# Head constants at the queries' eviction, four-head splits, earlier distance tables and selected-branch factors on GpSimd in a hybrid retention and sparse-attention layer

## The chip, the cores and the metric

The kernel runs on the 8 cores of one Trainium2 chip. Each core has a TensorE (matmuls; PE in the profile, its weight loads PEld), a VectorE (DVE), a ScalarE (ACT), a GpSimd (POOL) and a SyncE (SP) that here only issues DMAs. The metric is the device time in microseconds of the slowest core; lower is better. Every core computes 128 of the 1024 rows of the output and exchanges nothing with the others: what a row needs of earlier rows, its core computes itself.

## What is computed

One decoder layer, batch 1, 1024 positions, model width 1024, all float32. Two branches read the same projection: retention (8 heads) and a sparse attention with 16 query heads in 2 groups, whose three parts (compressed blocks, selected blocks, a window of 512) each have their own softmax and a sigmoid gate. There are 16 blocks and 16 are selected, so the selected part reads all earlier positions.

```python
h = rms_norm(x, norm_mix_pre[i]); proj = h @ w_in[i]           # split into r_q .. m_g
ret = silu(r_g) * group_norm_heads(retention(r_q, r_k, r_v), ret_gn_g[i])
# attention, per head with slope sl, scale = dk ** -0.5, for each of the parts c, s, w:
s_w = einsum(q, k_win) * scale - sl * (t - pos_w)              # ALiBi
p_w = softmax(where(valid_w, s_w, NEG)); o_w = p_w @ v_win
nsa = g[0] * o_c + g[1] * o_s + g[2] * o_w                     # g = sigmoid(n_g)
mix = (g_a * ret + g_b * nsa) @ w_out[i]; x = x + rms_norm(mix, norm_mix_post[i])
hf = rms_norm(x, norm_ffn_pre[i]); u, v = split(hf @ w_ffn_in[i])
x = x + rms_norm((silu(u) * v) @ w_ffn_out[i], norm_ffn_post[i])
x = x + sigmoid(rms(x) @ w_ple_gate[i]) * (p[i] @ w_ple[i])
```

## The kernel before

Each float32 operand of a matmul is split into a high part (a rounded copy by ScalarE) and a low part (the rest, a subtraction by VectorE), and each product is three matmuls: high by high, high by low, low by high (L306 to L308). Nothing is planned at run time: every engine runs a program written out by hand, and semaphores order them. The phases follow each other on every engine: norm and key sums, own retention with the queries' projection, keys and values, attention, tail.

**The weight stream.** Weights come in units of 128 x 1024. SP loads a unit into one of five stages (L280) once both splits of the unit that was there are made; ScalarE makes w_hi (L287) and VectorE w_lo (L295), up to four units ahead of TensorE.

**Own retention** (0.1 ms to 0.15 ms) projects rv0, rv1, rq and the three query chunks nq0 to nq2, each four units and one PSUM bank. After a chunk ScalarE copies it to nq and scales it by the row's inverse norm (L631). After nq0 ScalarE also copies the transposed keys and queries of the retention (rk_t, rq_t, L636), which VectorE spreads (rq_spread, L665) before it makes the next w_lo; after nq1 VectorE multiplies the retention's scores by a decay matrix (L670).

**Keys and values** ends with the hidden layer of the compression MLP (L1018, L1024), the window keys kw (L943 to L947) and the queries' transposes. A head's query is transposed into PSUM, 4 heads to a bank, and split one head at a time: ScalarE q_hi = bank x QSCALE (L894), VectorE q_lo = bank x QSCALE - q_hi (L957), where QSCALE = -scale / slope of the head. GpSimd makes the low part of the selected keys (ks_split_lo, L843), one group after ScalarE's high part of it (L896). SP waits for the window keys' low parts and then loads the distance tables dwin, dcmp and dsel (L1140), and ret_gn_g (gn_row), into the space of kc and kw.

**Attention** takes the 16 heads in 8 pairs. For a pair TensorE makes four scores: S0 and S1 (window and compressed, heads 0 and 1), S2 and S3 (selected). VectorE's B adds the distances and takes the row minimum (L1256; the distances and slopes do the ALiBi term), ScalarE's X takes the exponential and its row sum (L1206). For the window and compressed parts GpSimd makes gate / sum (L1180, L1183) and scales the compressed part (L1187), ScalarE's Z scales the window part (L1213). For the selected part VectorE's y takes the reciprocal of the sum of one head and multiplies by it and by the gate (L1261, L1264). Then TensorE transposes the probabilities in seven batches t0 to t6 (L1332), ScalarE and VectorE split each (h, L1218; l, L1269), and a0 to a6 multiply by the values (L1344, L1345). t0, t1 and t2 hold only window and compressed blocks; t3 is the first with selected ones and waits for both y. t2 uses the bank that l0 has read. VectorE's g folds the pair's result (L1275). Between these stand three units u of the gate projections in every round; e evicts a finished gate (L1233), and GpSimd turns it into a sigmoid (L1165) and, for two of the three gates, multiplies it into gn_row (L1170). The normed retention output is multiplied into gn_row first (L1192), which e of the first gate waits for. At the end GpSimd makes two products for the tail (L1554, L1556), and TensorE's r and i transpose gn_row and the last gate.

A round of each engine is one string; round r takes capitals for pair r and small letters for pair r-1:

```python
PE_ROUND = "S0 t0 t1 r0 i0 u0 S1 t2 a0 a1 S2 t3 a2 t4 u1 t5 a3 t6 a4 S3 u2 a5 a6".split()
DVE_ROUND = "B0 y0 l0 l1 B1 y1 l2 m0 B2 l3 l4 m1 w0 w1 l5 n0 l6 n1 B3 w2 g0 m2 n2".split()
ACT_ROUND = "h0 h1 w0 X0 h2 e0 X1 h3 h4 o0 w1 w2 h5 e1 h6 o1 X2 Z0 Z1 e2 f0 o2 X3".split()
```

r0, i0, o, m and n run in the last round alone; in the first one only u, S, B, X, Z, w and e run.

## Time and profile before

| | us |
|---|---|
| median of the runs shown | 547.55 (2 runs: 525.61 and 569.48) |
| profiled execution | 527.87 |
| its span, slowest core (core 1) | 526.0 |
| spans of the other cores | 517.3 to 521.9 |
| TensorE busy | 487.3 |
| VectorE busy | 361.0 |
| ScalarE busy | 314.7 |
| GpSimd busy | 64.7 |
| bytes moved | 90.86 MB, mean 173 GB/s |

The span runs from the first to the last instruction of a core; the profiled execution's time is 1.87 us more. All rows are from core 1 unless one says otherwise. In a timeline row the bracket gives the idle time of that engine just before the instruction and what ended it. The granted TensorE clock is at its full level in all the stretches that are spoken of here up to 380 us, and 0.91 on average from 380 to 420.

### The profile page before, as it was taken

The page shows a single profiled execution, that of the slowest core. Times are in us where ns is not written, and L with a number is a line of the kernel's source. Part 1 is how long each engine was busy: PE and PEld are TensorE (multiplying, and loading weights), DVE is VectorE, ACT ScalarE, POOL GpSimd, SP SyncE. Part 2 cuts the span into 40 slices and gives each one's busy share as a digit, 9 for nine tenths or more (in the row PEclk, how much of TensorE's full clock was granted, in tenths as well). Part 3 has the DMA queues.
Part 4 walks back from the last instruction along what each step waited for, and adds up shares of the span by engine and source line. Part 5 has one row for each costly group of instructions (what it writes and reads, how often), then busy time and mean ns, then how long its engine had stood idle before and what let it go on. Part 6 is the DMA issues. An engine that isn't in the chain of part 4 may idle for free.

```text
span 526.0 us, 7056 instructions; the slowest of 8 cores (517.3 to 526.0 us)
## 1 busy us (share of the span) xinstructions
PE 487.3 (93%) x2588; PEld 409.2 (78%) x2588; DVE 361.0 (69%) x535; ACT 314.7 (60%) x492; POOL 64.7 (12%) x74
## 2 busy tenths in 40 slices
PE   1999999999899999999899999999797899999966
PEld 1888788898699888987678888889674688888745
DVE  2711844357834554234789999999986999999876
ACT  4661643356733400114898888888575788878764
POOL 0003000200010000002521500411402600000011
PEclk9999999999999999999999999999997999999989
DMA  8994000487992211002822236941329999999951
GB/s 209 320 327 150 1 1 1 107 297 217 267 293 83 108 40 41 1 1 45 263 97 98 88 122 170 282 184 63 113 69 297 343 329 318 339 330 336 321 196 41
DMA packets 27667, 90.86 MB, mean 173 GB/s; under 512 B 3728, under 2 KB 4368, under 8 KB 27536
## 3 DMA queue, kind: packets, MB, share of 16 engines
q1 hardware_dynamic: 27632, 90.40, 54.3%
q8 instruction: 21, 0.34, 0.2%
q14 instruction: 14, 0.11, 0.1%
HBM read 89.86 MB, written 0.52 MB: 172 GB/s over the span
## 4 chain that ended last, share of the span: by engine, by line
PE 69%; DVE 13%; ACT 8%; DMA 6%; issue 3%; POOL 1%; SPq 0%; DVEq 0%; ACTq 0%; POOLq 0%
PE ps L306 20%; PE ps L308 20%; PE ps L307 19%; DMA stage<-in_weights 4%; DVE w_lo L295 4%; PE ps L1332 3%; ACT w_hi L287 3%; DVE probs_t_lo L1269 2%; PE ps L1344 2%; DVE probs L1256 2%; PE ps L1345 2%; PE ps L1018 1%; DVE probs L1264 1%; DMA x_turned<-in_x_t 1%; ACT probs_t_hi L1218 1%
## 5 line engine op out<-in xcount | busy, mean ns | idle before, releaser
L295 DVE TENSOR_TENSOR w_lo<-stage,w_hi 128x1024 fp32r<-128x1024 f32 (+2 forms) x146 | 179.1, 1255 | 33.4 <-ACT w_hi L287 30.8
L287 ACT ACTIVATE w_hi<-stage 128x1024 fp32r<-128x1024 f32 (+2 forms) x146 | 149.6, 1045 | 76.9 <-PE ps L308 63.5
L306 PE MATMUL ps<-w_hi,h_hi 128*128 128x512 f32 (+3 forms) x176 | 63.6, 361 | 12.6 <-DVE w_lo L295 12.5
L307 PE MATMUL ps<-w_lo,h_hi 128*128 128x512 f32 (+3 forms) x176 | 62.6, 356 | 0.0
L308 PE MATMUL ps<-w_hi,h_lo 128*128 128x512 f32 (+3 forms) x176 | 62.4, 355 | 0.0
L306 PE MATMUL ps<-w_hi,own_t_hi 128*128 128x512 f32 x120 | 49.2, 410 | 4.2 <-DVE w_lo L295 3.1
L308 PE MATMUL ps<-w_hi,own_t_lo 128*128 128x512 f32 x120 | 47.7, 398 | 0.0
L307 PE MATMUL ps<-w_lo,own_t_hi 128*128 128x512 f32 x120 | 47.7, 398 | 0.0
L306 PEld LDWEIGHTS ps<-w_hi,h_hi 128*128 128x128 f32 x176 | 33.7, 192 | 17.2 <-DVE w_lo L295 13.4
L1218 ACT ACTIVATE probs_t_hi<-ps 128x512 fp32r<-128x512 f32 x56 | 32.4, 594 | 16.4 <-PE ps L1345 10.2
L1269 DVE TENSOR_TENSOR probs_t_lo<-ps,probs_t_hi 128x512 fp32r<-128x512 f32 x56 | 37.0, 684 | 3.3 <-ACT probs_t_hi L1218 3.1
L1332 PE MATMUL ps<-ident,probs 128*128 128x128 f32 x224 | 32.7, 274 | 5.5 <-DVE probs_t_lo L1269 4.1
L1206 ACT ACTIVATE probs<-probs,least 128x640 f32<-128x640 f32 (+2 forms) x48 | 36.8, 770 | 1.2 <-DVE least L1256 1.2
L308 PEld LDWEIGHTS ps<-w_hi,h_lo 128*128 128x128 f32 x176 | 33.7, 192 | 4.8
L307 PEld LDWEIGHTS ps<-w_lo,h_hi 128*128 128x128 f32 x176 | 33.8, 192 | 3.7
L306 PE MATMUL ps<-h_hi,w_hi 128*128 128x512 f32 (+2 forms) x96 | 35.3, 367 | 0.0
L308 PE MATMUL ps<-h_hi,w_lo 128*128 128x512 f32 (+2 forms) x96 | 35.2, 367 | 0.0
L307 PE MATMUL ps<-h_lo,w_hi 128*128 128x512 f32 (+2 forms) x96 | 35.2, 366 | 0.0
L306 PEld LDWEIGHTS ps<-w_hi,own_t_hi 128*128 128x128 f32 x120 | 23.2, 193 | 12.1 <-DVE w_lo L295 4.3
L1332 PEld LDWEIGHTS ps<-ident,probs 128*128 128x128 f32 x224 | 25.4, 140 | 9.0 <-issue 4.9
L479 DVE TENSOR_TENSOR x_split_lo<-x_rows,x_split_hi 128x512 fp32r<-128x512 f32 x14 | 9.6, 691 | 28.4 <-ACT x_split_hi L427 28.4
L308 PEld LDWEIGHTS ps<-w_hi,own_t_lo 128*128 128x128 f32 x120 | 23.1, 192 | 5.0
(219 smaller groups left out, 990.8 us busy)
## 6 DMA issues: line engine op xcount, KB each, us to landing
stage<-in_weights SPq DMA_DIRECT2D x140, 512.0 KB, 12.1
x_rows<-in_x SPq DMA_DIRECT2D x8, 512.0 KB, 15.3
x_turned<-in_x_t SPq DMA_DIRECT2D x7, 512.0 KB, 11.7
stage<-in_weights SPq DMA_DIRECT2D x4, 304.0 KB, 5.1
w1k<-in_w_k SPq DMA_DIRECT2D x1, 1152.0 KB, 10.8
stage<-in_weights SPq DMA_DIRECT2D x2, 384.0 KB, 7.5
x_turned<-in_x_t SPq DMA_DIRECT2D x2, 256.0 KB, 6.5
dmat<-in_consts SPq DMA_DIRECT2D x1, 512.0 KB, 5.6
```

Of the source, the lines that this page charges most:

```text
L287: self.nc.scalar.activation(self.hi[u % self.PAIRS][:, 0:self.U.width(u)], self.stage(u), ACT.Copy)\
L295: self.nc.vector.tensor_tensor(self.lo[u % self.PAIRS][:, 0:w], self.stage(u), self.hi[u % self.PAIRS][:, 0:w].bitcast(F32), ALU.subtract)\
L306: nc.tensor.matmul(out, a[0], b[0], start=start, stop=False)
L307: nc.tensor.matmul(out, a[0], b[1], start=False, stop=False)
L308: return nc.tensor.matmul(out, a[1], b[0], start=False, stop=stop)
L1206: m = nc.scalar.activation(e[:, hh, a:a + size], e[:, hh, a:a + size], ACT.Exp, bias=self.least[:, slot, b, hh:hh + 1], scale=-1.0, accum_ ...
L1218: nc.scalar.activation(self.t_hi[:, i % 2, :], K.ps[:, 4 + i % 2, :], ACT.Copy).then_inc(self.high, 1)
L1256: m = nc.vector.tensor_tensor_reduce(e[:, hh, a:a + size], src, d[:], SLOPE[2 * pair + hh], 3e38, ALU.add, ALU.min, self.least[:, slot, b, ...
L1269: nc.vector.tensor_tensor(self.t_lo[:, i % 2, :], K.ps[:, 4 + i % 2, :], self.t_hi[:, i % 2, :].bitcast(F32), ALU.subtract)\
L1332: m = nc.tensor.transpose(K.ps[:, 4 + i % 2, col:col + P], self.E[pair % 2][:, hh, a:a + P], K.ident[:])
L1344: nc.tensor.matmul(self.O, v, self.t_hi[:, i % 2, cols], start=(n == 0 and c == 0), stop=False)
L1345: m = nc.tensor.matmul(self.O, v, self.t_lo[:, i % 2, cols], start=False, stop=(n == NBATCH - 1 and c == 1))
```

## The change

There are four parts.

1. The query chunks are evicted by VectorE instead of ScalarE, and by pieces: each piece is multiplied by the row's inverse norm and, head by head, by QSCALE, which comes as 16 more columns of the constants. The pieces are cut where heads begin and at the chunks' borders: two for nq0 (480 and 32 columns), three for nq1 (64, 384, 64), two for nq2 (32, 480). The step stands behind the w_lo of its chunk and ahead of rq_spread and of the decay product.
2. The splits L894 and L957 then need no factor and take a whole bank, four heads, at a time: 4 instructions each instead of 16.
3. The window keys kw move up by 12.75 KB, into the place of the spent w1k. SP loads the three distance tables as soon as the hidden layer of the key MLP is computed; only ret_gn_g still waits for the window keys.
4. For the selected part GpSimd makes 1 / sum as a power and gate / sum for both heads of a pair at once, after its work on the other two parts. VectorE's y has one multiplication by that weight and no reciprocal, and y0 moves behind l0 and l1. On GpSimd the new wait for the pair's last exponential stands ahead of the next round's sigmoids and products, ahead of L1192 in the first round, and ahead of the last sigmoid and the tail's products after the last.

The semaphores of the transposed x are used again for later DMAs, whose waits then count from 16 (AFTER_X).

```diff
-_PARTS = [("valid", 1), ("xi", RH), ("zeta", PAST * RH), ("ident", P), ("dmat", RH * P),
+_PARTS = [("valid", 1), ("qs", NH), ("xi", RH), ("zeta", PAST * RH), ("ident", P), ("dmat", RH * P),
+    put("qs", np.array(QSCALE)[None, :])
+AFTER_X = 16
@@ OwnRetention
+    PIECES = (((0, 480), (480, 512)), ((512, 576), (576, 960), (960, 1024)), ((1024, 1056), (1056, 1536)))
@@ OwnRetention.scalar
-            else:
-                c = QUERIES.index(name)
-                nc.scalar.activation(K.nq[:, c * HALF:(c + 1) * HALF], K.ps[:, self.NQ_BANK[c], :], ACT.Copy, scale=own)\
-                    .then_inc(K.nq_out, 1)
@@ OwnRetention.vector
+        own, by_head = K.rstd[:, PAST:NT], K.const("qs").unsqueeze(2)
         for name in self.ORDER:
             a, b = units_of(S, name)
             for u in range(a, b):
                 S.split_low(dve, u + S.PAIRS)
+            if name in QUERIES:
+                c = QUERIES.index(name)
+                dve.wait_ge(S.used, b)
+                dve.wait_ge(self.v_out, 2)
+                for a in self.PIECES[c]:
+                    cols, heads = slice(*a), slice(a[0] // DK, -(-a[1] // DK))
+                    n = heads.stop - heads.start
+                    shape = lambda ap: ap.rearrange("p (h d) -> p h d", h=n)
+                    m = nc.vector.scalar_tensor_tensor(
+                        out=shape(K.nq[:, cols]), in0=shape(K.ps[:, self.NQ_BANK[c], a[0] - c * HALF:a[1] - c * HALF]), scalar=own,
+                        in1=by_head[:, heads, :].to_broadcast([P, n, (a[1] - a[0]) // n]), op0=ALU.mult, op1=ALU.mult)
+                m.then_inc(K.nq_out, 1)
@@ KeysAndValues
-        self.kw = K.place("kw", [DK, NG, WKEYS], F32, x)
+        self.kw = K.place("kw", [DK, NG, WKEYS], F32, x + 12.75)
@@ KeysAndValues.scalar
                 act.wait_ge(self.q_turned, b + 1)
-                for j in range(self.HPB):
-                    i = self.HPB * b + j
-                    nc.scalar.activation(K.q_hi[:, i, :], self.q_bank(b)[:, j * P:(j + 1) * P], ACT.Copy, scale=QSCALE[i])\
-                        .then_inc(self.q_high, 1)
+                heads = slice(self.HPB * b, self.HPB * (b + 1))
+                nc.scalar.activation(flat(K.q_hi[:, heads, :]), self.q_bank(b), ACT.Copy).then_inc(self.q_high, 1)
@@ KeysAndValues.vector
-                dve.wait_ge(self.q_high, self.HPB * (b + 1))
-                for j in range(self.HPB):
-                    i = self.HPB * b + j
-                    nc.vector.scalar_tensor_tensor(out=K.q_lo[:, i, :], in0=self.q_bank(b)[:, j * P:(j + 1) * P], scalar=QSCALE[i],
-                                                   in1=K.q_hi[:, i, :].bitcast(F32), op0=ALU.mult, op1=ALU.subtract)\
-                        .then_inc(self.q_low, 1)
+                dve.wait_ge(self.q_high, b + 1)
+                heads = slice(self.HPB * b, self.HPB * (b + 1))
+                nc.vector.tensor_tensor(flat(K.q_lo[:, heads, :]), self.q_bank(b), flat(K.q_hi[:, heads, :]).bitcast(F32), ALU.subtract)\
+                    .then_inc(self.q_low, 1)
@@ Attention
-DVE_ROUND = "B0 y0 l0 l1 B1 y1 l2 m0 B2 l3 l4 m1 w0 w1 l5 n0 l6 n1 B3 w2 g0 m2 n2".split()
+DVE_ROUND = "B0 l0 l1 y0 B1 y1 l2 m0 B2 l3 l4 m1 w0 w1 l5 n0 l6 n1 B3 w2 g0 m2 n2".split()
@@ Attention.sync
-        sp.wait_ge(K.kv_mapped, 2)
-        sp.wait_ge(K.kw_low, 2 * NG)
+        sp.wait_ge(K.cmp_hidden, 1)
         for name, dst, done in (("dwin", self.dwin, self.d_win), ("dcmp", self.dcmp, self.d_win), ("dsel", self.dsel, self.d_sel)):
             a, b = CONST_AT[name]
             sp.dma_start(dst[:], self.A["consts"][:, a:b]).then_inc(done, 16)
+        sp.wait_ge(K.kv_mapped, 2)
+        sp.wait_ge(K.kw_low, 2 * NG)
         sp.dma_start(K.gn_row[:], self.A["ret_gn_g"][0].partition_broadcast(P)).then_inc(self.gn_landed, 16)
@@ Attention.gpsimd, in the loop over the pairs, behind the product L1187
+            pool.wait_ge(self.e_sel, 2 * pair + 2)
+            sel = lambda t: t[:, slot, SEL, :]
+            nc.gpsimd.tensor_tensor(sel(self.inv), sel(self.total), K.power[:, 8:10], ALU.pow).then_inc(self.i_sel, 1)
+            pool.wait_ge(self.i_sel, pair + 1)
+            nc.gpsimd.tensor_tensor(sel(self.weight), sel(self.inv), self.gates[:, SEL, 2 * pair:2 * pair + 2], ALU.mult)\
+                .then_inc(self.w_sel, 1)
@@ Attention.vector, step y
-                dve.wait_ge(self.e_sel, 2 * pair + n + 1)
-                nc.vector.reciprocal(self.inv[:, slot, SEL, n:n + 1], self.total[:, slot, SEL, n:n + 1]).then_inc(self.i_sel, 1)
-                dve.wait_ge(self.i_sel, 2 * pair + n + 1)
+                dve.wait_ge(self.w_sel, pair + 1)
                 sel = e[:, n, E_SEL:E_SEL + SEQ]
-                nc.vector.tensor_scalar(sel, sel, self.inv[:, slot, SEL, n:n + 1],
-                                        self.gates[:, SEL, 2 * pair + n:2 * pair + n + 1], ALU.mult, ALU.mult).then_inc(self.c_sel, 1)
+                nc.vector.tensor_scalar(sel, sel, self.weight[:, slot, SEL, n:n + 1], None, ALU.mult).then_inc(self.c_sel, 1)
```

## Rows read from the trace of the kernel before

**Rows 1.** The page: busy time of the engines, and its costliest group (busy, mean ns, idle before).

```profile
PE 487.3 (93%) x2588; PEld 409.2 (78%) x2588; DVE 361.0 (69%) x535; ACT 314.7 (60%) x492; POOL 64.7 (12%) x74
...
L295 DVE TENSOR_TENSOR w_lo<-stage,w_hi 128x1024 fp32r<-128x1024 f32 (+2 forms) x146 | 179.1, 1255 | 33.4 <-ACT w_hi L287 30.8
```

**Rows 2.** Timelines (start, duration in us, ...), query chunks: ScalarE, VectorE, TensorE.

```profile
133.15 0.67 ACT L631 ACTIVATE nq<-ps,rstd 128x512 f32<-128x512 f32 x1
...
134.83 1.41 DVE L665 COPY rq_spread<-ps 64x512 f32<-64x512 f32 x2 [0.33 <-ACT rq_t L636]
136.27 4.94 DVE L295 TENSOR_TENSOR w_lo<-stage,w_hi 128x1024 fp32r<-128x1024 f32 x4
...
142.44 1.92 DVE L295 TENSOR_TENSOR w_lo<-stage,w_hi 128x1024 fp32r<-128x1024 f32 x2
...
137.55 0.50 PE L306 MATMUL ps<-w_hi,h_hi 128*128 128x512 f32 x1 [1.29 <-DVE w_lo L295]
...
144.90 0.39 PE L306 MATMUL ps<-w_hi,h_hi 128*128 128x512 f32 x1
```

**Rows 3.** Timelines, the split of eight queries on ScalarE and on VectorE.

```profile
244.25 1.41 ACT L894 ACTIVATE nq_split_hi<-ps 96x128 fp32r<-96x128 f32 x8
...
245.03 1.67 DVE L957 SCALAR_TENSOR_TENSOR nq_split_lo<-ps,nq_split_hi 96x128 fp32r<-96x128 f32 x8
```

**Rows 4.** Start of attention: chain of waits; GpSimd's, TensorE's and VectorE's timelines.

```profile
245.36 3.34 DMA d_cmp<-in_consts
...
246.68 4.73 POOL L843 TENSOR_TENSOR ks_split_lo<-ks,ks_split_hi 96x1024 fp32r<-96x1024 f32 x2 [90.92 <-ACT ks_split_hi L896]
...
251.25 0.47 PE L306 MATMUL ps<-kw_hi,nq_split_hi 96*128 96x512 f32 x1 [1.61 <-DVE least L1256]
...
258.93 1.07 PE L1332 MATMUL ps<-ident,probs 128*128 128x128 f32 x8 [0.89 <-ACT probs L1213]
...
252.67 0.82 DVE L1256 CUSTOM_DVE_ANT_0 probs<-ps,d_win 128x640 f32<-128x640 f32 x1 [0.17 <-PE ps L308]
```

**Rows 5.** The same stretch on core 0: VectorE's timeline and GpSimd's.

```profile
246.42 0.81 DVE L1256 CUSTOM_DVE_ANT_0 probs<-ps,d_win 128x640 f32<-128x640 f32 x1
...
247.37 2.57 DVE L295 TENSOR_TENSOR w_lo<-stage,w_hi 128x1024 fp32r<-128x1024 f32 x1
249.87 0.81 DVE L1256 CUSTOM_DVE_ANT_0 probs<-ps,d_win 128x640 f32<-128x640 f32 x1
...
244.10 4.76 POOL L843 TENSOR_TENSOR ks_split_lo<-ks,ks_split_hi 96x1024 fp32r<-96x1024 f32 x2 [90.91 <-ACT ks_split_hi L896]
```

**Rows 6.** Rounds 5 and 8: VectorE, GpSimd and TensorE beside each other.

```profile
332.86 4.77 DVE L295 TENSOR_TENSOR w_lo<-stage,w_hi 128x1024 fp32r<-128x1024 f32 x2
...
333.30 3.25 POOL L1170 TENSOR_TENSOR gn_row<-gn_row,gates 128x1024 f32<-128x1024 f32 x1
...
338.29 0.39 PE L1344 MATMUL ps<-probs_t_hi,v_sel 128*128 128x256 f32 x1 [0.71 <-DVE probs_t_lo L1269]
...
371.75 2.36 POOL L1554 TENSOR_TENSOR x_pre<-x_own,row_ffn_pre 128x1024 f32<-128x1024 f32 x1
...
372.35 2.31 DVE L1264 TENSOR_SCALAR probs<-probs,inv_total,branch_gate 128x1024 f32<-128x1024 f32 x1
```

**Rows 7.** Round 3: TensorE before t2, and y0 on VectorE.

```profile
296.46 0.63 PE L1332 MATMUL ps<-ident,probs 128*128 128x128 f32 x4 [0.64 <-DVE probs_t_lo L1269]
...
294.54 1.18 DVE L1264 TENSOR_SCALAR probs<-probs,inv_total,branch_gate 128x1024 f32<-128x1024 f32 x1
```

**Rows 8.** Round 4: last exponential's end, y1, t3, and GpSimd's power over four columns.

```profile
309.20 0.19 ACT L1206 ACTIVATION_READ_ACCUMULATOR probs<-probs,least 128x1 f32 x1
...
313.37 0.81 DVE L1264 TENSOR_SCALAR probs<-probs,inv_total,branch_gate 128x1024 f32<-128x1024 f32 x1
...
314.72 0.60 PE L1332 MATMUL ps<-ident,probs 128*128 128x128 f32 x4
...
314.93 1.01 POOL L1180 TENSOR_TENSOR inv_total<-total,power 128x4 f32<-128x4 f32 x1 [6.38 <-ACT probs L1206]
```

More of the change, by code:

```diff
@@ L363, in __init__ @@
         self.ss, self.square_inv = (K.place(n, [P, NT], F32, z + 40 + i / 32) for i, n in enumerate(("ss", "mean_inv")))
-        self.t_landed = [sem(f"x_turned_landed{k}") for k in range(NK + 1)]
+        then = ["dmat", "cmp", "d_win", "d_sel", "gn", "tail", "out", "", ""]
+        K.t_landed = self.t_landed = [sem(f"x_turned{k}_landed_then_{then[k]}") for k in range(NK + 1)]
         self.x_landed = K.S.landed[K.S.STAGES:K.S.STAGES + NT]
@@ L589, in __init__ @@
                                           (("gn_stats", [P, RH, 6], 0), ("gn_mv", [P, RH, 2], 192), ("gn_rstd", [P, RH], 256)))
-        self.copied, self.zeroed, self.landed = sem("own_copied"), sem("own_zeroed"), sem("dmat_landed")
+        self.copied, self.zeroed, self.landed = sem("own_copied"), sem("own_zeroed"), K.t_landed[0]
         self.v_out, self.state_out, self.q_out = sem("rv_out"), sem("state_out"), sem("rq_out")
@@ L666, in vector @@
             if name == "nq1":
-                dve.wait_ge(self.landed, 16)
+                dve.wait_ge(self.landed, AFTER_X + 16)
                 for half in range(2):
@@ L779, in __init__ @@
         self.kw_out, K.kw_low = sem("kw_out"), self.kw_low
-        self.pe_copied, self.hidden = sem("pe_copied"), sem("cmp_hidden")
-        self.loaded, self.zeroed = sem("cmp_loaded"), sem("cmp_zeroed")
+        K.cmp_hidden = sem("cmp_hidden")
+        self.pe_copied, self.hidden = sem("pe_copied"), K.cmp_hidden
+        self.loaded, self.zeroed = K.t_landed[1], sem("cmp_zeroed")
         self.biased, self.active = sem("cmp_biased"), sem("cmp_active")
@@ L870, in scalar @@
             .then_inc(self.gated, 1)
[L871 removed]
+        act.wait_ge(self.loaded, AFTER_X + 16 * 6)
         for src, dst in self.pe_parts():
@@ L1014, in tensor @@
         pe.wait_ge(self.zeroed, 5)
-        pe.wait_ge(self.loaded, 16 * 6)
+        pe.wait_ge(self.loaded, AFTER_X + 16 * 6)
         for l in range(CMP_LEN):
@@ L1100, in __init__ @@
         self.mixed, self.m_high, K.m_low = sem("mixed"), sem("mix_high"), sem("mix_low")
-        self.d_win, self.d_sel, self.gn_landed, self.zeroed = (sem(n) for n in ("d_win_landed", "d_sel_landed", "gn_landed", "pad_zeroed"))
+        (self.d_win, self.d_sel, self.gn_landed), self.zeroed = K.t_landed[2:5], sem("pad_zeroed")
         self.s_win, self.s_sel = sem("win_scores"), sem("sel_scores")
@@ L1250, in take @@
                 if pair == 0:
-                    dve.wait_ge(*((self.d_win, 32) if br == WIN else (self.d_sel, 16)))
+                    dve.wait_ge(*((self.d_win, AFTER_X + 32) if br == WIN else (self.d_sel, AFTER_X + 16)))
                 nc.vector.nop(nofuse=True)
@@ L1305, in take @@
                         pe.wait_ge(K.kv_ks_low, g + 1)
-                pe.wait_ge(K.kv_q_low, NH // 2 * (g + 1))
+                pe.wait_ge(K.kv_q_low, NG * (g + 1))
                 if pair == 0:
-                    pe.wait_ge(K.kv_q_low, NH if br == SEL else NH // 2)
+                    pe.wait_ge(K.kv_q_low, 2 * NG if br == SEL else NG)
                 q = (K.q_hi[:, 2 * pair + hh, :], K.q_lo[:, 2 * pair + hh, :])
@@ L1507, in __init__ @@
         self.p_hi, self.p_lo = K.pair("p_split", [P, PLE // P, P], x + 8)
-        self.landed, self.stored, self.x_gained = sem("tail_landed"), sem("stored"), sem("x_gained")
+        self.landed, self.stored, self.x_gained = K.t_landed[5], K.t_landed[6], sem("x_gained")
         self.silu_made, self.v_out = sem("ffn_silu"), sem("ffn_v_out")
@@ L1552, in products @@
         nc = self.nc
-        pool.wait_ge(self.landed, 16 * 5)
+        pool.wait_ge(self.landed, AFTER_X + 16 * 5)
         nc.gpsimd.tensor_tensor(self.x_pre[:], self.x[:], self.ffn_pre[:], ALU.mult).then_inc(self.x_gained, 1)
@@ L1572, in scalar @@
         self.split(high, act, "out0")
-        act.wait_ge(self.landed, 16 * 5)
+        act.wait_ge(self.landed, AFTER_X + 16 * 5)
         nc.scalar.activation(self.p_hi[:], self.p_in[:], ACT.Copy).then_inc(self.p_high, 1)
@@ L1731, in layer @@
         K.gain_pre, K.power = K.place("gain_pre", [P, NK], F32, at + 0.875), K.place("power", [P, 16], F32, at + 0.9375)
-        K.rstd, K.half_rstd = K.place("rstd", [P, NT], F32, at + 0.8125), K.place("half_rstd", [P, 1], F32, at + 0.84375)
+        K.rstd, K.half_rstd = K.place("rstd", [P, NT], F32, at + 0.84375), K.place("half_rstd", [P, 1], F32, at + 0.90625)
         K.S = WeightStream(K, U, A["weights"])
```

7 lines of the change are left out of this document (3 added, 4 removed).

## The prediction, made from the kernel before

> **What bounds the kernel now.** I read the page first: TensorE is busy for 487.3 of 526.0 us [rows 1]. So the kernel gains only where TensorE waits. 38.7 us are not busy; most lie at the start, at the norms and at the seams of the stages. Then I went through TensorE's timeline stage by stage and kept only the instructions with idle time before them. In the stretches that the change touches there are ten worth a look: 1.29 us in the query projections [rows 2], 1.61 and 0.89 at the start of attention [rows 4], 0.28, 0.64 and 0.28 at the same place of three rounds [rows 7], 0.71 in round 5 [rows 6], and 1.82, 0.51 and 0.81 in the last round, where no scores are left to fill TensorE. Third I read VectorE, ScalarE and GpSimd in those stretches. What the reader is to see there: VectorE instructions that take two to three times their usual time whenever a long GpSimd instruction runs beside them [rows 5, 6]. I call the attention rounds 0 to 8; round r makes the scores of head pair r and finishes pair r-1.
>
> **Query scaling moved from ScalarE to VectorE (L631, new pieces).** ScalarE loses three evictions; the first stands ahead of rk_t and rq_t and takes 0.67 us [rows 2]. VectorE gains seven pieces, two, three and two to a chunk. VectorE was idle from 134.50 until rq_spread started at 134.83, and the two 512-wide copies from PSUM took 1.41, 0.70 each [rows 2]. The 480-wide piece then costs about 0.65 and the 32-wide one at most the 0.28 of a 96x128 instruction [rows 3]; back to back I take 0.8. rq_t comes 0.5 us sooner, so nothing else is late: the pieces run 134.50 to 135.3, the copies to 136.7 instead of 136.24, and the w_lo behind them, for which TensorE stood idle [rows 2], is late by **+0.5**. Next comes the last w_lo of chunk 2: it ran from 142.44 and takes 1.2. With +0.5 and the three pieces of chunk 1 (0.9 us) it ends at about 145.1; TensorE reads it at 144.90 plus 0.5 [rows 2]. That is covered, by 0.3 us. Bounds: a gain of 0.3, if only the smaller of the two shifts counts; a loss of 3.1, if each of the first five pieces costs a whole 0.70 (1.4 for chunk 0 less 0.33 of idle time, 2.1 for chunk 1 less the 0.3, 0.2 more behind them).
>
> **Splits of four heads.** Eight ScalarE instructions took 1.41 us and eight on VectorE 1.67 [rows 3]. Two of 512 elements take 1.2 to 1.34 (0.67 each, rows 2) and 1.2 to 1.4. The first scores are not waiting for them, as TensorE does a gate unit until 247.06. But the ks split on ScalarE starts about 0.26 us sooner, and with it GpSimd's two ks_split_lo [rows 4].
>
> **Distance tables sooner.** SP issues the three loads when the compression MLP's hidden layer is done (223.5), into space that the moved kw tile leaves. The table d_cmp was on the chain before B0 [rows 4]; now all have landed by about 232 and B0 can start when VectorE is free, near 248.5 instead of 250.12. The idle 1.61 us before S1 goes. But core 0 shows what follows when the tables are early: its B0 ran at 246.42, with no idle time, and then w_lo took 2.57 us (its mean is 1.255, [rows 1]), until 1.1 us past the end of GpSimd's ks_split_lo (248.86), and the second B ran at 249.87 [rows 5]. Core 0 is 2.58 us ahead of core 1 before this stretch (first ks_split_lo at 244.10 and 246.68); its second B is ahead by 2.80 (249.87 and 252.67) [rows 4, 5]. So early tables gave 0.2 us, not 1.6: the next thing late is w_lo behind GpSimd. With the 0.26 of the earlier split the path to the first transposes (258.93) shortens by **-0.4**; bounds 0 and -1.7. The three issues (0.47 each) no longer stand ahead of gn_row and the weight loads; nothing waits for either there.
>
> **Selected-branch factors on GpSimd, y0 behind l1.** VectorE loses 16 reciprocals; y keeps its 0.81 [rows 8]. GpSimd gains a power and a product per pair. The nearest row, a power over four columns, takes 1.01 [rows 8], the product 0.2; with the hand-overs 1.4 us after the last exponential of a pair. Call that exponential's end T (309.39 in rows 8). VectorE reaches y0 at T+1.8 to T+2.1 (B0, l0 and l1 come first), so the factor is ready 0.4 to 0.7 before it is asked for. l0 no longer stands behind y0, so the waits of t2 for l0 go: 0.28, 0.64 and 0.28 [rows 7], **-1.2**.
>
> GpSimd's new wait has work queued behind it: the gate sigmoids and the gn_row products, which now start after T instead of 1.5 to 9 us before it. For TensorE's i0 in the last round that means 374.7 instead of 372.5, for the first gain (needed by ScalarE at 265.4) about 264.4: both nearly hidden. What is not hidden is where the long products land. In the trace a GpSimd product over 1024 columns and a VectorE instruction on SBUF did not overlap: two w_lo took 4.77 us with a product in it that had started at 333.30 and ended at 336.55: 1.2 for the first w_lo, then the product's 2.4, then 1.1; and y0 took 2.31 with a product from 371.75 to 374.11, ending 0.55 after it [rows 6]. So each waits for the other's end.
> - Round 5: the product at 333.30 leaves this place, and TensorE's 0.71 with it, **-0.7**.
> - Rounds 3 and 6: sigmoid (0.6) and then the product stand ready at T+2.1, with y0 just ahead. The product gets its turn after y0, T+2.85 to T+5.25. y1, ready at T+3.75, ends at T+5.8 instead of T+4.8. t3 ran at T+5.33 [rows 8], and l2, behind y1, delays the products of probabilities by about 0.85. Twice, **+1.7**.
> - Round 1: gn_row by o (2.4 us) now follows the first pair's factor, 262.0 to 264.4, ahead of y0 (ready at 262.3). y1 ends near 266.6, t3 starts at 266.7 instead of 265.2; part comes back, because ScalarE is the later one there, **+1.0**; bounds 0 and +2.
> - Round 8: the tail's products start 3.5 us later; y0 precedes them, y1 ends at 378.2 instead of 377.44, **+0.7**; bounds -0.5 and +3.
>
> If the instructions only stretched each other, the price would be that of the y0 at 294.54, 1.18 instead of 0.81 [rows 7, 8]: 0.37 a meeting, which the 0.6 us between y1 and t3 would cover. The Trainium skill, SBUF — State Buffer, "SBUF: two separate sides", says that VectorE and GpSimd share a port pair as an exclusive lock for a whole instruction and not as a split of bandwidth. By stretching the sum would be -1.9, by the lock it is the +1.6 below; the 4.77 and the 2.31 agree with the lock.
>
> **The sum.** 0.5 - 0.4 - 1.2 - 0.7 + 1.7 + 1.0 + 0.7 = +1.6 us. The profiled execution took 527.87 us (span 526.0, 1.87 around it), so I predict **529.5 us**, 0.3% more. The two runs shown took 525.61 and 569.48, and their median 547.55 is only their middle, 19.7 above the profiled execution. A change of 2%, 10.6 us, is about what a measurement of this kernel can tell from no change.
>
> **Rivals.**
> 1. *The collisions cost nothing* (0.30). The products meet B, l and y differently than I lined up, or the pauses between y1 and t3 cover them. For it: the starts on which I rely lie within 0.3 us of each other. Against: 4.77 and 2.31 [rows 6]. Without +1.7, +1.0 and +0.7: **526.0 us**; with the -1.7 for the tables besides, 524.7.
> 2. *GpSimd's product is first* (0.15): slower than before. If y0 is ready after T+2.15 it stands behind the whole product. In round 3, with two products, y0 ends at T+5.1 and y1 behind the second at T+8.1, t3 2.9 late instead of 0.85; in round 6 1.6 instead of 0.85; in round 8 3.0 instead of 0.7. That is +5.1 on the forecast: **534.6 us**. It decides if y0 is ready 0.1 us later than lined up above, or if the power is 0.3 us shorter, as it may be with two columns.
> 3. *VectorE becomes the bound in the query chunks* (0.08): each piece costs as much as a whole chunk, the upper bound 3.1 instead of 0.5: **532.1 us**. It decides once the pieces of chunk 1 pass 1.2 us.
> 4. *The tables' change does nothing* (0.07): w_lo behind GpSimd keeps B1 where it is, 0 instead of -0.4: 529.9.
>
> **How the numbers follow.** The forecast has 0.40, from 527 to 532. The mechanisms all lie within 523 to 537: the lower end is rival 1 with all three bounds of gain, the upper one rivals 2 and 3 together. The time of a kernel is here the median of few runs, and runs as far apart as the two shown would put a median of such a pair at 529.5 + 19.7 = 549; some of that must be in the range, or it leaves out more than 2 in 10. Hence 522 to 547, with 523 to 537 as the range of the mechanisms. Faster by over 2% needs 517.3, below every case: 0.04. Slower by over 2% needs 538.4, more than rivals 2 and 3 together: 0.07, for what neither of them names. Within 2%: 0.89.
>
> **What would show it.** Step by step: idle time before the w_lo wait near 137.5 of about 1.8 instead of 1.29; d_cmp landed before 235 and B0 within 0.2 us of the last query split; w_lo after B0 longer than 2 us; no idle time before t2 in rounds 2, 3 and 6; the factor's product 1.4 us after each pair's last exponential; y1 of rounds 3 and 6 longer than 1.5 us with a gn_row product ending just before it ends; w_lo in round 5 back at 2.35 for two. If y0 and y1 all take 0.81, rival 1 holds; if y0 of round 3 takes over 2 us, rival 2. The prediction is wrong altogether if TensorE's idle time grows somewhere that this list does not name.

## Result and profile after

The changed kernel takes **531.32 us** (530.73 to 533.82), the kernel before beside it 525.48: ratio 1.0117, 95% interval 1.0097 to 1.0136. That is 1.2% slower, within the 2% of "no change", 1.8 us above the forecast; but against the kernel before beside it the kernel lost 5.8 us where the sum said 1.6. Its profiled execution took 531.16 us, span 529.3 (core 3), which stands to 527.87 and 526.0 of before (core 1, whose d_cmp was late, [rows 4]).

The page after, its busy engines and two of its groups, beside [rows 1]; the last line is the row of the kernel before that answers to the third:

```profile
PE 488.6 (92%) x2588; PEld 411.9 (78%) x2588; DVE 365.5 (69%) x514; ACT 312.6 (59%) x477; POOL 69.8 (13%) x90
...
L298 DVE TENSOR_TENSOR w_lo<-stage,w_hi 128x1024 fp32r<-128x1024 f32 (+2 forms) x146 | 176.6, 1239 | 31.6 <-ACT w_hi L290 29.1
...
L1348 PE MATMUL ps<-ident,probs 128*128 128x128 f32 x224 | 34.0, 282 | 8.9 <-DVE probs L1281 7.5
...
L1332 PE MATMUL ps<-ident,probs 128*128 128x128 f32 x224 | 32.7, 274 | 5.5 <-DVE probs_t_lo L1269 4.1
```

The two last rows show where the loss lies: before its transposes of probabilities TensorE was idle for 8.9 us, 7.5 of them for y (L1281), where it had been 5.5, and the same 224 transposes were busy for 34.0 us instead of 32.7. To see in which rounds, I took the time of each round from ScalarE's timeline, from one o_low to the next (in round 3 after, from 293.93 to 313.34). It repeats within 0.2 us over the cores wherever the clock is the same. Core 3, in us; the first row is the stretch from the first transposes of the queries (L1045 after; the expectations call it the turn of kw) to the first transposes of probabilities; the columns behind "after" are experiments told below:

| | before | after | e5 | e3 | e4 | e8 | e9 | e12 |
|---|---|---|---|---|---|---|---|---|
| start | 16.0 | 15.7 | 16.0 | 15.7 | 15.7 | 15.7 | 15.7 | 15.7 |
| round 1 | 16.6 | 16.5 | 16.6 | 16.8 | 16.5 | 16.5 | 16.6 | 16.4 |
| 2 | 16.2 | 15.6 | 16.0 | 15.7 | 15.7 | 15.7 | 15.8 | 15.7 |
| **3** | 16.2 | **19.4** | 15.6 | 15.8 | 15.3 | 15.7 | 15.2 | 17.9 |
| 5 | 16.5 | 15.4 | 16.5 | 15.4 | 15.4 | 15.4 | 15.4 | 15.4 |
| **6** | 16.0 | **16.6** | 15.7 | 15.8 | 15.4 | 15.6 | 15.4 | 16.5 |
| **8** | 13.6 | **16.6** | 14.2 | 14.1 | 13.3 | 13.9 | 12.2 | 16.0 |

Rounds 4 and 7 are the same everywhere. (The runs e5, e6, e7 and c2 were made while some cores had a lower granted clock in nearly every run: I use no times of them, only rounds from cores with a mean clock of 0.986 or more.) Attention as a whole grew by 4.7: rounds 3, 6 and 8 lost 6.9, and the start and rounds 1, 2 and 5 gained 2.1.

Round 3 after, in the timelines (start, duration) of GpSimd, VectorE and TensorE; in the changed kernel L1204 is the factor's power, L1183 a gn_row product, L1281 y, L1348 a transpose:

```profile
295.52 0.70 POOL L1204 TENSOR_TENSOR inv_total<-total,power 128x2 f32<-128x2 f32 x1 [8.39 <-ACT probs L1225]
296.31 0.20 POOL L1206 TENSOR_TENSOR weight<-inv_total,branch_gate 128x2 f32<-128x2 f32 x1
296.47 0.62 POOL L1178 TENSOR_SCALAR gates<-gates 128x512 f32<-128x512 f32 x1
297.17 2.40 POOL L1183 TENSOR_TENSOR gn_row<-gn_row,rg_raw 128x1024 f32<-128x1024 f32 x1
299.71 2.63 POOL L1183 TENSOR_TENSOR gn_row<-gn_row,gates 128x1024 f32<-128x1024 f32 x1
...
296.10 1.29 DVE L1285 TENSOR_TENSOR probs_t_lo<-ps,probs_t_hi 128x512 fp32r<-128x512 f32 x2
297.31 2.81 DVE L1281 TENSOR_SCALAR probs<-probs,weight 128x1024 f32<-128x1024 f32 x1
...
300.93 1.97 DVE L1281 TENSOR_SCALAR probs<-probs,weight 128x1024 f32<-128x1024 f32 x1
...
302.95 0.68 PE L1348 MATMUL ps<-ident,probs 128*128 128x128 f32 x4 [2.28 <-DVE probs L1281]
```

The power over two columns took 0.70, not 1.01 [rows 8], so the product began at 297.17, 0.14 us ahead of y0. y0 waited for its end (299.57) and ended 0.55 later; y1 did the same behind the second product. The Trainium skill, SBUF — State Buffer, "SBUF: two separate sides", says that of the two engines the one that starts first gets the port pair; this trace agrees, 297.17 before 297.31. (The last round of e3, below, has starts 0.05 us apart and both outcomes.) That is the prediction's rival 2 at the place and for the reason that it names. But t3's wait is 2.28, 1.6 more than the 0.64 that left the round [rows 7], and the round lost 3.2. The other half stands in the granted clock. Columns of the next view, windows of 1 us behind t3: the window, its length, busy time of each engine, then granted clock, DMA share, GB/s.

```profile
302.00:303.00 1.00, 0.04 (x1) 0.05 (x1) 1.00 (x2) 0.29 (x2) 0.98 (x2) 1.00 0.00 0
303.00:304.00 1.00, 1.00 (x6) 0.82 (x7) 1.00 (x2) 0.33 (x1) 0.92 (x2) 0.73 0.00 0
304.00:305.00 1.00, 1.00 (x7) 1.00 (x7) 1.00 (x3) 0.27 (x1) 0.45 (x2) 0.50 0.00 0
305.00:306.00 1.00, 1.00 (x5) 0.90 (x5) 0.24 (x1) 0.33 (x1) 0.00 (x0) 0.50 0.00 0
306.00:307.00 1.00, 1.00 (x4) 0.79 (x3) 0.70 (x2) 1.00 (x2) 0.00 (x0) 0.56 0.03 8
307.00:308.00 1.00, 1.00 (x8) 0.83 (x7) 1.00 (x1) 0.47 (x2) 0.00 (x0) 1.00 0.00 0
```

Behind the pause TensorE ran at 0.50 of full speed, 1.2 instead of 2.4 GHz, until nearly 307: what is missing to 1.00 in the four windows from 303 is 0.27, 0.50, 0.50 and 0.44, together 1.7 us. This time counts as busy, so a list of idle times doesn't show it. 1.6 and 1.7 make the 3.2, roughly. Core 2 shows the price apart: the same pause, but no fall of the clock, and its round 3 took 17.9 instead of the 19.1 to 19.4 of the seven others.

```profile
299.02 0.66 PE L1348 MATMUL ps<-ident,probs 128*128 128x128 f32 x4 [2.26 <-DVE probs L1281]
...
299.00:310.00 11.00, 10.98 (x71) 9.74 (x72) 10.32 (x18) 9.43 (x16) 1.96 (x4) 1.00 0.41 119
```

Round 8 after has the same, with both y behind a product of the tail (L1570, L1572), and i0 waits for the last sigmoid:

```profile
378.56 0.62 POOL L1178 TENSOR_SCALAR gates<-gates 128x512 f32<-128x512 f32 x1
379.14 2.38 POOL L1570 TENSOR_TENSOR x_pre<-x_own,row_ffn_pre 128x1024 f32<-128x1024 f32 x1
381.60 2.67 POOL L1572 TENSOR_TENSOR row_ffn_pre<-row_ffn_pre,row_mix_post 128x1024 f32<-128x1024 f32 x1
...
379.40 5.41 DVE L1281 TENSOR_SCALAR probs<-probs,weight 128x1024 f32<-128x1024 f32 x2
...
379.23 1.09 PE L1392 MATMUL ps<-ident,gates 128*128 128x128 f32 x8 [1.60 <-POOL gates L1178]
...
384.87 0.68 PE L1348 MATMUL ps<-ident,probs 128*128 128x128 f32 x4 [3.16 <-DVE probs L1281]
```

The queries' chunks after, in VectorE's and TensorE's timelines and the window that holds them (columns as above):

```profile
135.97 0.88 DVE L662 SCALAR_TENSOR_TENSOR nq<-ps,rstd,consts 128x480 f32<-128x480 f32 x2
136.76 1.40 DVE L680 COPY rq_spread<-ps 64x512 f32<-64x512 f32 x2
138.19 4.63 DVE L298 TENSOR_TENSOR w_lo<-stage,w_hi 128x1024 fp32r<-128x1024 f32 x4
142.85 1.00 DVE L662 SCALAR_TENSOR_TENSOR nq<-ps,rstd,consts 128x64 f32<-128x64 f32 x3
...
139.47 0.69 PE L309 MATMUL ps<-w_hi,h_hi 128*128 128x512 f32 x1 [1.82 <-DVE w_lo L298]
...
134.00:144.00 10.00, 7.09 (x23) 5.11 (x23) 9.16 (x13) 6.82 (x8) 0.00 (x0) 0.83 0.79 252
```

The pieces cost what was forecast (0.88 and 1.00 against 0.8 and 0.9), TensorE waits 1.82 on this core instead of 1.29 on core 1 before [rows 2]; and on this core the clock fell here too (0.83 in this window).

### The profile page after: what moved, and what is told of

The parts are those of the page before. It is cut to its first block, busy times and chain, and to the rows that moved or that the text cites. A ratio compares the mean times of both kernels' runs of the same rounds, so it can differ in the third digit from the quotient of the medians.

```text
span 529.3 us, 7040 instructions; the slowest of 8 cores (522.5 to 529.3 us)
## 1 busy us (share of the span) xinstructions
PE 488.6 (92%) x2588; PEld 411.9 (78%) x2588; DVE 365.5 (69%) x514; ACT 312.6 (59%) x477; POOL 69.8 (13%) x90
## 4 chain that ended last, share of the span: by engine, by line
PE 74%; DVE 10%; ACT 8%; issue 4%; DMA 3%; POOL 1%; SPq 0%; DVEq 0%; ACTq 0%; POOLq 0%
PE ps L309 21%; PE ps L311 20%; PE ps L310 20%; PE ps L1348 4%; ACT w_hi L290 3%; DVE w_lo L298 3%; DVE probs L1281 2%; PE ps L1360 2%; PE ps L1361 2%; DMA stage<-in_weights 2%; PE ps L1030 1%; ACT probs L1225 1%; DVE probs_t_lo L1285 1%; DMA x_turned<-in_x_t 1%; ACT probs_t_hi L1237 1%
## 5 line engine op out<-in xcount | busy, mean ns | idle before, releaser
L298 DVE TENSOR_TENSOR w_lo<-stage,w_hi 128x1024 fp32r<-128x1024 f32 (+2 forms) x146 | 176.6, 1239 | 31.6 <-ACT w_hi L290 29.1
L309 PE MATMUL ps<-w_hi,h_hi 128*128 128x512 f32 (+3 forms) x176 | 64.0, 364 | 14.2 <-DVE w_lo L298 14.2
L309 PEld LDWEIGHTS ps<-w_hi,h_hi 128*128 128x128 f32 x176 | 34.0, 193 | 18.9 <-DVE w_lo L298 15.1
L1348 PE MATMUL ps<-ident,probs 128*128 128x128 f32 x224 | 34.0, 282 | 8.9 <-DVE probs L1281 7.5
L1348 PEld LDWEIGHTS ps<-ident,probs 128*128 128x128 f32 x224 | 26.3, 144 | 12.4 <-DVE probs L1281 9.0
```

The lines of the kernel that those rows point to most:

```text
L298: self.nc.vector.tensor_tensor(self.lo[u % self.PAIRS][:, 0:w], self.stage(u), self.hi[u % self.PAIRS][:, 0:w].bitcast(F32), ALU.subtract)\
L309: nc.tensor.matmul(out, a[0], b[0], start=start, stop=False)
L1348: m = nc.tensor.transpose(K.ps[:, 4 + i % 2, col:col + P], self.E[pair % 2][:, hh, a:a + P], K.ident[:])
```

## Experiments

All ratios are to the kernel before, run beside each. 

**e1: the factors alone**, on the kernel before (GpSimd's power and product, y with one factor, the order):

```diff
-DVE_ROUND = "B0 y0 l0 l1 B1 ...
+DVE_ROUND = "B0 l0 l1 y0 B1 ...
+            pool.wait_ge(self.e_sel, 2 * pair + 2)
+            ... power, product .then_inc(self.w_sel, 1)
```

> The kernel before with one part of the change only: GpSimd's power and product for the selected branch, y with one factor, y0 behind l1. Theory (the loss is made by GpSimd's long products, which now stand behind the last exponential of a pair and so beside y0 and y1): the nine rounds of attention differ by -0.1, -0.5, +3.1, 0, -1.1, +0.6, 0 and +3.1 between the two traces, together +5.0, so 525.5 + 5.0 = 530.5 us, ratio 1.0095. Rival (the loss comes from the queries' scaling, the earlier tables or the moved loads): 525.5 - 1.2 for the waits of t2, 524.3 us, ratio 0.998 or less.

Measured: 1.0077 (1.0051 to 1.0103), 4.0 us; rounds 3 and 8 took 18.9 and 16.8. The rival is out.

**e2: the factors back on VectorE** in the changed kernel, with the old place of y0 (e1's diff reversed).

> The changed kernel with that same part undone: reciprocals on VectorE and the old place of y0; queries' scaling, four-head splits and earlier tables stay. Theory: -5.0 us against the changed kernel, 526.3 us, ratio to before 1.0015; what is left is the +1 in the queries and the -0.33 ahead of the first transposes. Rival: it stays at 530 to 531 us, ratio 1.010.

Measured: 1.0021 (0.9999 to 1.0042), and every round as before. Of the 1.17% the factors' part is 0.77 by e1 and 0.96 by e2.

**e3: a longer power.**

```diff
-            nc.gpsimd.tensor_tensor(sel(self.inv), sel(self.total), K.power[:, 8:10], ALU.pow)
+            nc.gpsimd.tensor_tensor(both(self.inv), both(self.total), K.power[:, 8:12]..., ALU.pow)   # CMP and SEL
```

> The changed kernel, but the power for the selected branch is taken over four columns (the compressed branch's two are computed again, to the same values), so it takes about 1.01 instead of 0.70 us and all that follows on GpSimd stands ready 0.3 us later. Theory (it is a race for who asks first; in the changed kernel GpSimd's product starts at 297.17 and y0 could at 297.31): y0 now comes first in rounds 3 and 6 and takes 0.74, its wait moves to y1. y1 ends 1.6 us sooner in round 3, 0.45 sooner in round 6; in round 8 the two stand within 0.1 us of each other, 1.6 sooner or nothing. Together -2.0 to -3.7: 527.6 to 529.3 us, ratio 1.004 to 1.007, faster with a longer instruction. Rival (the y instructions are long for another reason than who comes first, or both are stretched while they overlap): 531.3 us or up to 0.6 more, ratio 1.011 to 1.012.

Measured: **1.0010** (0.9988 to 1.0032). An instruction that is 0.3 us longer, eight times, made the kernel 1.07% faster. Round 3, timelines of VectorE, GpSimd and TensorE:

```profile
294.07 0.75 DVE L1283 TENSOR_SCALAR probs<-probs,weight 128x1024 f32<-128x1024 f32 x1
...
295.70 1.93 DVE L1283 TENSOR_SCALAR probs<-probs,weight 128x1024 f32<-128x1024 f32 x1
...
294.25 2.84 POOL L1183 TENSOR_TENSOR gn_row<-gn_row,rg_raw 128x1024 f32<-128x1024 f32 x1
...
297.69 0.66 PE L1350 MATMUL ps<-ident,probs 128*128 128x128 f32 x4 [0.25 <-DVE probs L1283]
```

Now y0 comes first and takes 0.75, and the product, asked for at 294.25, takes 2.84 since it waits for y0. This is the order that the prediction had lined up. It costs less than forecast: t3 waits 0.25, and rounds 3 and 6 take 0.5 and 0.4 more than in e4 below, where nothing collides, against 0.85 each in the sum. The gain over the changed kernel is larger than I expected (-2.0 to -3.7): round 3 fell by 3.6, 2.0 of them the shorter wait of t3, and most of the rest the low clock that went with it. Round 1, with the later product, shows the clock once more: TensorE waits 1.6 there, and the round took 16.8 us on four cores and 18.1 to 18.3 on the four whose clock fell.

In round 8 y0 and the tail's first product stand 0.05 us apart on every core. Here are y0 and the product on core 7, then both y and the product on core 3:

```profile
374.40 2.98 DVE L1283 TENSOR_SCALAR probs<-probs,weight 128x1024 f32<-128x1024 f32 x1
374.45 2.38 POOL L1572 TENSOR_TENSOR x_pre<-x_own,row_ffn_pre 128x1024 f32<-128x1024 f32 x1
...
371.79 3.52 DVE L1283 TENSOR_SCALAR probs<-probs,weight 128x1024 f32<-128x1024 f32 x2
371.84 2.92 POOL L1572 TENSOR_TENSOR x_pre<-x_own,row_ffn_pre 128x1024 f32<-128x1024 f32 x1
```

The recorded starts are in the same order, but on core 7 the product ran at once and y0 waited, and on the seven others it was the reverse. The round took 17.0 us on core 7 and 14.1 on core 3: a race this close is not settled by the program.

**e4: the products behind both y.**

```diff
+                    pool.wait_ge(self.c_sel, 2 * (GATE_ROUND[n] + 1))      # ahead of each gn_row product
+        pool.wait_ge(self.c_sel, 2 * PAIRS)                                # ahead of the tail's products
         K.tail_products(pool)
```

> The changed kernel, but GpSimd's gn_row products of rounds 3 and 6 and the two products of the tail wait until both y of that round are done. Theory: all y of rounds 3, 6 and 8 take 0.74; -3.1 in round 3 at most, -0.7 in round 6 and -1.5 in round 8, where the 1.6 us before i0 stays: 526 us, ratio 1.001. In round 3 the second product then ends near 304.6 instead of 302.3, and with it the factors of the window branch: if Z0, the next thing late, gives that back, 528.3 us, ratio 1.005. Rival (not the products but the factor's own hand-over makes y late): 531 us, ratio 1.011.

Measured: **0.9944** (0.9920 to 0.9968), faster than both kernels. The y of rounds 3, 6 and 8 take 0.75 or less; the late factors of the window branch cost nothing (round 3 is 15.3). The size was missed: against the changed kernel round 3 fell by 4.1, round 6 by 1.2 and round 8 by 3.3, where 3.1, 0.7 and 1.5 were expected. The first two forecasts left out the waits of t2, which the new order also takes away (0.6 and 0.2, e5); 0.6 of the third is the low clock's (e12), and the rest stays open.

**e5: the order alone** on the kernel before (y0 behind l1).

> The kernel before with one edit: y0 stands behind l1 on VectorE, the factors stay there. Theory: t2 no longer waits in rounds 2, 3 and 6 (0.28, 0.64 and 0.28), and no long product of GpSimd has moved: -1.2 us, ratio 0.998. Rival (part of the +5.0 in the rounds is the order's, since y0 and with it t3 come 1.3 us later): 0 or up to +2 us, ratio 1.000 to 1.004.

Measured in the rounds: -0.2, -0.6 and -0.2 in rounds 2, 3 and 6, as forecast for t2. But y0 now meets the tail's product in round 8, and t3 waits 2.40. The round took 14.2 on core 3 and 14.8 to 15.0 on cores 2, 4, 5, 6 and 7, against 13.6: both theories hold in part, and the rounds together change by -0.4 to +0.4. The wait is 2.40 on all of them; they differ by the clock. The first line is core 6 behind the pause, the second core 3 (columns as above):

```profile
376.00:380.00 4.00, 3.73 (x20) 3.15 (x19) 3.38 (x6) 1.72 (x3) 0.00 (x0) 0.61 0.00 0
...
376.00:381.00 5.00, 3.62 (x28) 3.02 (x27) 4.60 (x9) 3.04 (x6) 0.00 (x0) 1.00 0.00 0
```

**e6 and e11: the queries alone** (seven pieces, four-head splits) on the kernel before.

```diff
-                nc.scalar.activation(K.nq[:, c * HALF:(c + 1) * HALF], ..., ACT.Copy, scale=own)
+                for a in self.PIECES[c]: ... nc.vector.scalar_tensor_tensor(out=..., scalar=own, in1=by_head..., mult, mult)
```

> The kernel before with the queries' scaling in seven pieces on VectorE and the splits of four heads; factors, order and tables as before. The prediction's terms: +0.5 for the pieces, 0 to -0.26 for the splits, so +0.4 us, ratio 1.001. Between the two traces the stretch from the turn of rq to inner's product grew by 1.6 us on the mean of four cores, with a spread of 4 us, so the rival is +1.6 us, ratio 1.003; and if each piece costs a whole 0.70 it is +3.1, ratio 1.006.

> The queries' scaling and the four-head splits alone on the kernel before, a second time. In the trace of the first run the first transposes of attention come 15.7 us after the turn of kw on two cores (before 16.03), but 16.4 and 18.3 on others, and the stretch in the retention stage is 0.7 longer on the mean of the cores. Theory: +0.4 to +0.8 us, ratio 1.001 to 1.0015. Rival (table loads that come late behind the shorter splits cost what 18.3 shows, on the slowest core): +2.5, ratio 1.005.

e11 measured 1.0024 (1.0005 to 1.0042), 1.3 us. The stretch from the turn of rq to inner's product is 15.6 us with the pieces (mean over 8 cores of each of eight kernels, 15.1 to 16.4) and 14.9 without (three kernels, 14.6 to 15.4): +0.8, though the two groups overlap. It varies by 4 us over the cores of one kernel, since the stage also waits for weights, and the slowest core sets the time. The first transposes come after 15.7 instead of 16.0 us, though the tables are as late as before: the 0.3 is the splits'. Only where a table lands last is it lost: on four cores of e6 (16.4 to 18.3) and two of e11 (16.0). Core 1 of e6, whose stretch took 18.3, from the chain of waits:

```profile
245.03 4.96 DMA d_cmp<-in_consts
250.02 0.09 issue
250.12 0.82 DVE probs L1268
```

**e7: the tables alone** (kw moved, loads issued at cmp_hidden).

> The kernel before with the earlier distance tables alone (kw moved, the three loads issued when the hidden layer is done). Theory (what is late behind B0 is w_lo, which waits for GpSimd's ks_split_lo): the stretch from the turn of kw to the first transposes shrinks by 0.1 to 0.3 us from 16.03, ratio 0.9995. Rival (without the shorter splits of the queries B0 is not ready sooner either): 0. The other rival is the full wait of 1.6 us, ratio 0.997.

Measured: 16.0 on cores 2, 3 and 6, as before: nothing. The early tables are worth something only as cover for such a core as the one above: with them the stretch was 15.7 on every core of the changed kernel, where that core took 2.6 more.

**c2 and e9: each piece of work in its gap.** The changed kernel with every sigmoid and gn_row by o ahead of the wait for e_sel, the products behind both y:

```diff
+            for n in range(len(GATES)):
+                if pair == GATE_ROUND[n]: sigmoid(n)
             pool.wait_ge(self.e_sel, 2 * pair + 2)
...
+                    if pair == GATE_ROUND[n] + 1 and n % 2 and n // 2 in (RG, MA):
+                        pool.wait_ge(self.c_sel, 2 * pair); products(n)
```

> The changed kernel with GpSimd's program laid out by what VectorE does beside it: each gate sigmoid and the product gn_row by o ahead of the wait for the pair's last exponential, gn_row products and the tail's products behind both y. Theory: against the run with the products behind y (524.7 us, ratio 0.994) the 1.6 us before i0 and the 1.25 before t3 in round 1 go: 522 us, ratio 0.989. Rival: a sigmoid that waits for its tanh holds the factor up in rounds 3 and 7, and these two gains are given back: ratio 0.994.

> The kernel of the run c2 again, beside the two others of this call. On cores with an undisturbed clock its rounds were 15.2 (round 3), 15.4 (round 6) and 12.15 us (round 8) instead of 19.4, 16.6 and 16.6 in the changed kernel. Theory: -4.85 in attention against the kernel before, +0.8 in the queries: 521.5 us where before takes 525.5, ratio 0.992. Rival (the end of the kernel gives it back): 0.996 or more.

Measured: **0.9927** (0.9908 to 0.9946), 521.05 us. Against e4 round 8 fell by another 1.1 and i0 waits no more. The 1.26 us before t3 in round 1 went as well and brought nothing: smaller waits, up to 0.5, came in its place and the round stayed at 16.6.

**e10: the same with the queries as before.**

> The kernel of the run above with the queries' scaling and the splits head by head as in the kernel before; it keeps the earlier tables and GpSimd's factors in their gaps. Theory: the +0.8 of the pieces (mean over eight cores of the stretch in the retention stage, six kernels with the pieces against four without) goes, the 0.33 of the four-head splits comes back: -0.5 us against the run above, ratio to before 0.991. Rival (the pieces cost nothing on the slowest core): +0.3, ratio 0.9925.

Measured: **0.9881** (0.9856 to 0.9906), 519.32 us, the best of all. It is 1.7 us below e9 where I expected 0.5: the mean stretch fell by 0.9, the slowest core by more. Round 8 of e10 in VectorE's and GpSimd's timelines:

```profile
367.48 1.41 DVE L1284 TENSOR_SCALAR probs<-probs,weight 128x1024 f32<-128x1024 f32 x2
...
368.97 2.37 POOL L1573 TENSOR_TENSOR x_pre<-x_own,row_ffn_pre 128x1024 f32<-128x1024 f32 x1 [2.29 <-DVE probs L1284]
```

The two y that took 5.41 take 1.41, and the product still takes its 2.37.

**e8: halves.** Each product of 1024 columns as two of 512:

```diff
-                    nc.gpsimd.tensor_tensor(K.gn_row[:], K.gn_row[:], factor, ALU.mult).then_inc(self.gained, 1)
+                    for cols in halves:
+                        m = nc.gpsimd.tensor_tensor(K.gn_row[:, cols], K.gn_row[:, cols], factor[:, cols], ALU.mult)
+                    m.then_inc(self.gained, 1)
```

> The changed kernel with every product of 1024 columns on GpSimd (gn_row by its factors, the tail's two) cut into two of 512, issued one behind the other; the work and its place are the same. Theory (a y on VectorE waits for the end of the one GpSimd instruction that runs, and gets in before the next): a wait is at most 1.2 instead of 2.4 us. y1 then ends 1.9 us sooner in round 3, 0.8 in round 6 and 1.9 in round 8: -4.5 us of the changed kernel's 531.3, ratio to before 1.003. Rival (the wait lasts as long as GpSimd has work of this kind): no change, ratio 1.010 to 1.012.

Measured: **0.9961** (0.9937 to 0.9985). Round 3, VectorE and GpSimd:

```profile
296.06 1.69 DVE L1283 TENSOR_SCALAR probs<-probs,weight 128x1024 f32<-128x1024 f32 x1
...
298.56 0.89 DVE L1283 TENSOR_SCALAR probs<-probs,weight 128x1024 f32<-128x1024 f32 x1
...
295.92 2.98 POOL L1184 TENSOR_TENSOR gn_row<-gn_row,rg_raw 128x512 f32<-128x512 f32 x2
```

y0 waits for the first half only and gets in before the second. The lock is per instruction. y0 waits 0.9 instead of 2.1, TensorE makes no pause before t3, and the clock stays up. By e12 the clock is worth 1.5 us in round 3 and 0.6 in round 8; rounds 3, 6 and 8 fell by 7.4 together where the theory had 4.5, so that is most of why it beat the 1.003.

**e12: the pauses filled.** Work for TensorE in the two pauses; y and products as in the changed kernel:

```diff
-                for a in range(0, keys, HALF):
+                for _ in range(2 if (pair, n) == (3, 2) else 1):        # the scores before t3, twice
+                    for a in range(0, keys, HALF):
...
+                if (pair, n) == (PAIRS - 1, 1):
+                    for _ in range(2): m = turn(K, self.sig[:, MB, :], ...)
+                    m.then_inc(self.sig_turned, 1)
```

> The changed kernel with more work for TensorE in its two long pauses: in round 3 the selected scores before t3 are computed twice to the same values (1.4 us), in round 8 the turn of the last gate is repeated twice after a1 (1.7 us), to the same values, and mix waits for the last. No y and no product of GpSimd moves. In the changed kernel the granted clock falls to 0.50 behind the pause of 2.28 us in round 3, for 3.3 us, and behind that of 3.16 us in round 8, for 3.5 us; the round's time grew by 3.1 where the pause explains 1.6 (2.28 instead of 0.64). Theory (half of what the two rounds lost is the low clock, and it follows from TensorE doing nothing): the pauses are 0.9 and 1.4 us, the clock stays at 1.00, round 3 takes 17.7 instead of 19.4, round 8 15.0 instead of 16.6: -3.3 us with 3.1 us more work, ratio to before 1.005. Rival (the clock falls for another reason, or the pause alone sets the time): both rounds as in the changed kernel, ratio 1.0117.

Measured: **1.0066** (1.0045 to 1.0088): 3.1 us more work on the bounding engine, and 0.5% faster than the changed kernel. TensorE before t3 on core 3, and a window that begins ahead of that wait and runs past the end of the round (columns as above):

```profile
298.68 0.66 PE L1349 MATMUL ps<-ident,probs 128*128 128x128 f32 x4 [0.93 <-DVE probs L1281]
...
293.90:313.30 19.40, 18.47 (x116) 16.08 (x115) 18.12 (x32) 14.88 (x31) 7.53 (x8) 1.00 0.26 83
```

The clock stays at 1.00, and round 3 fell by 1.5 on core 3 and took 17.9 on all eight, the same as core 2 of the changed kernel, whose clock had not fallen: that is the low clock's share. Round 8 fell by 0.6 instead of 1.6: at full speed TensorE came to the next transposes earlier than their buffer was free and waited 0.81 there, which the low clock had covered.

The Trainium skill, TensorE: Matmul & The Clock Gate, "Part 1: The HAM clock gate", says that the throttled rate is the default and that activity releases it. This trace agrees: with matmuls in the pause whose results nobody needed, the clock stayed at 1.00 behind it.

## Why the prediction was right and wrong

- **Within 2%, about 529.5:** 531.32 is within 2% and 1.8 above. Part of that nearness is luck: the forecast adds its sum to 527.87, one execution, and the median of the kernel before is 525.48. The change itself was missed: +5.8 us, where the sum had +1.6.
- **The mechanism:** GpSimd's long products moved behind the last exponential and stand beside y, as forecast; the lock holds for a whole instruction (e3, e8), and not by stretching. The y0 of 1.18 at 294.54 [rows 7], which the prediction took for the price of stretching, was the lock too. On the same core GpSimd ran this product; it ended at 295.16 and y0 0.56 later, as behind the others (0.55):

```profile
291.96 3.20 POOL L1170 TENSOR_TENSOR gn_row<-gn_row,gates 128x1024 f32<-128x1024 f32 x1
```

- **The step that failed: "sigmoid (0.6) and then the product stand ready at T+2.1, with y0 just ahead"**, twice for +1.7, and "y0 precedes them", +0.7. It took the power at 1.01 from a row with four columns. With 0.70 the product was ready at T+1.72 (T is 295.45 in round 3), y0 at T+1.86. The rival's own condition, "if the power is 0.3 us shorter, as it may be with two columns", was met. 0.15 was too little: the operation has two columns and the only price at hand had four, so both orders stood equally open. What came is rival 2, also by the prediction's own sign (y0 of round 3 over 2 us: 2.81). By TensorE's waits its prices were near in two rounds of three: 2.28 with 0.64 of before gone, against its 2.9; 3.16 in round 8, against 3.0; but 0.77 against 1.6 in round 6, as only one product is there and y1 came free. Its 534.6 was 3.3 too high. In the order that the sum was built on, the collisions of rounds 3 and 6 cost 0.9 together and not 1.7 (e3 against e4).
- **A term that no case had: the clock.** Each pause was priced at its own length. Behind 2.28 and 3.16 us of pause the clock stood at half rate. In round 3 that cost 1.5 us (e12; 1.7 by the windows). In round 8 it lasted as long but e12 got only 0.6 back, because a wait of 0.81 for a buffer returned. With it rounds 3 and 8 cost +3.8 (3.2, with the 0.6 of t2 also given back) and +3.1, where the forecast had 0.85 and 0.7.
- **"Both nearly hidden":** missed for i0. TensorE waited 1.60 for the last sigmoid in round 8, and with that sigmoid ahead of the new wait the round took 1.1 less (e9 against e4).
- **t2, -1.2:** right, -1.0 (e5). **Round 5, -0.7:** right in sign, -1.1. **Round 6, +0.85:** 0.6 and the 0.2 of t2, right by another path (y0 behind the product, not y1). **Round 1, +1.0:** missed, -0.1; TensorE waits 1.26 before t3, but that round has other waits that take its place (e9).
- **Tables and splits, -0.4:** -0.3 measured, and w_lo behind GpSimd was the next thing late, as forecast from core 0: it takes 2.87 between the first two B. But all of it is the splits' (e6, e11); the tables alone gave nothing (e7). **Query pieces, +0.5:** mis-sized, +0.8 on the mean core and 1.3 us with the splits' gain in it on the slowest (e11).
- **The arithmetic:** without the lock's three terms the sum is -1.8 and the time 526.1; the prediction has -1.9 and 526.0.

By the terms measured (rounds of core 3, which is why they need not add up to the time exactly): 0.8 - 0.3 - 1.0 - 1.1 + 3.8 + 0.8 - 0.1 + 3.1 = +6.0, against 5.8 between the medians.
